# A trunk layer: FFN shift and scale in four pieces of 512 columns, and a reordered opening

**Trace summary.** One profiled execution on the slowest core, in us unless ns is written; L12 is line 12 of the kernel. 1 busy time (PEld: TensorE's weight loads), 2 busy tenths in 40 slices (PEclk: granted clock), 3 DMA queues, 4 the chain that ended last, 5 costly groups with the idle time before them and its releaser, 6 DMA issues.

```text
span 778.7 us, 12557 instructions
## 1 busy us (share of the span) xinstructions
PE 749.1 (96%) x4754; PEld 677.3 (87%) x4754; DVE 488.0 (63%) x784; ACT 282.0 (36%) x496; POOL 76.3 (10%) x119
## 2 busy tenths in 40 slices
PE   4899998999799999999999999999999999999997
PEld 2589997789678878999999999999999988778785
DVE  3653555786866988575555565555555667856754
ACT  5533522121223287433233233232332423346443
POOL 4230023122111801000000000000000000000000
PEclk9999999999899999999999999999999999999999
DMA  9963119684478431231222212222222146653662
GB/s 305 360 174 112 55 38 249 164 184 124 160 242 266 163 100 55 80 110 55 81 80 80 81 54 81 81 62 82 72 81 81 54 155 200 212 173 125 214 210 89
DMA packets 98813, 104.07 MB, mean 134 GB/s; under 512 B 6919, under 2 KB 79783, under 8 KB 98647
## 3 DMA queue, kind: packets, MB, share of 16 engines
q1 hardware_dynamic: 93287, 91.64, 38.5%
q0 software_dynamic: 3632, 10.20, 4.8%
q10 hardware_dynamic: 1856, 1.71, 0.8%
HBM read 100.75 MB, written 2.80 MB: 133 GB/s over the span
## 4 chain that ended last, share of the span: by engine, by line
PE 86%; DVE 6%; issue 3%; ACT 2%; DMA 1%; SPq 0%; POOL 0%; DVEq 0%; ACTq 0%; POOLq 0%
PE PAIR L1877 48%; PE PAIR L2092 24%; PE PAIR L1896 4%; PE PAIR L1866 3%; PE PAIR L1825 1%; PE PAIR L1812 1%; DMA POSC<-in_pos_col_dram 1%; PE PAIR L1948 1%; ACT WHI L996 1%; DVE WLO L1258 1%; PE PAIR L2048 1%; DVE XE L1486 1%; DVE T L1676 0%; DMA RAW<-in_w_in_dram 0%; PE PAIR L1842 0%
## 5 line engine op out<-in xcount | busy, mean ns | idle before, releaser
L1877 PE MATMUL PAIR<-Hhi,WHI 128*128 128x320 f32 x904 | 213.0, 312 | 3.1 <-DVE MODROW L1301 2.4
L1877 PE MATMUL PAIR<-Hhi,WLO 128*128 128x320 f32 x904 | 211.0, 309 | 0.0
L1877 PE MATMUL PAIR<-Hlo,WHI 128*128 128x320 f32 x904 | 210.9, 310 | 0.0
L1877 PEld LDWEIGHTS PAIR<-Hhi,WHI 128*128 128x128 f32 x904 | 152.6, 188 | 6.2 <-DVE MODROW L1301 4.0
L1877 PEld LDWEIGHTS PAIR<-Hlo,WHI 128*128 128x128 f32 x904 | 152.8, 188 | 0.0
L1877 PEld LDWEIGHTS PAIR<-Hhi,WLO 128*128 128x128 f32 x904 | 152.6, 188 | 0.0
L1258 DVE TENSOR_TENSOR WLO<-RAW,WHI 128x1024 fp32r<-128x1024 f32 (+1 forms) x69 | 83.9, 1224 | 32.9 <-ACT WHI L996 28.2
L1191 ACT ACTIVATE UP<-PAIR 128x128 f32<-128x128 f32 x132 | 36.5, 350 | 146.9 <-PE PAIR L1877 146.9
L1741 DVE TENSOR_SCALAR CV<-UP,FW 128x642 f32<-128x642 f32 x44 | 24.4, 555 | 99.0 <-ACT UP L1191 99.0
L1745 DVE SCALAR_TENSOR_TENSOR CV<-UP,FW,CV 128x642 f32<-128x642 f32 x88 | 78.1, 888 | 11.1 <-DVE CV L1741 1.4
L996 ACT ACTIVATE WHI<-RAW 128x1024 fp32r<-128x1024 f32 (+1 forms) x69 | 71.6, 1048 | 10.7 <-DMA RAW<-in_w_in_dram 9.4
(11 more groups left out here) (276 smaller groups left out, 898.9 us busy)
## 6 DMA issues: line engine op xcount, KB each, us to landing
RAW<-in_ffn_up_dram SPq DMA_DIRECT2D x44, 512.0 KB, 3.8
RAW<-in_ffn_down_dram SPq DMA_DIRECT2D x44, 512.0 KB, 4.2
RAW<-in_w_in_dram SPq DMA_DIRECT2D x20, 512.0 KB, 7.6
RAW<-in_ada_w_dram SPq DMA_DIRECT2D x20, 512.0 KB, 4.7
WLOA<-in_ada_w_dram SPq DMA_DIRECT2D x16, 512.0 KB, 6.8
HALL<-in_ada_w_dram SPq DMA_DIRECT2D x10, 512.0 KB, 10.5
RAW<-in_w_out_dram SPq DMA_DIRECT2D x10, 512.0 KB, 6.3
X<-in_x_sample_dram POOLq DMA_DIRECT2D x4, 512.0 KB, 6.7
```

What stands on the lines that cost most here:

```text
L1877: last = pe.matmul(t[:, 512 * half:512 * half + HALF], w[:, n_or_slot, cols(k)], h[:, k, HALF * half:HALF * half + HALF], start=(k == 0 an ...
```

**Old kernel.**

| what | before |
|---|---|
| time, median of 3 | 779.68 us (779.37 to 782.33) |
| profiled execution's own time | 780.89 us |
| its span in the trace | 778.7 us |
| TensorE matmul busy | 749.1 us (96%) |
| TensorE weight load busy | 677.3 us (87%) |
| VectorE busy | 488.0 us (63%) |
| ScalarE busy | 282.0 us (36%) |
| GpSimd busy | 76.3 us (10%) |
| moved by DMA | 104.07 MB, mean 134 GB/s |

**Computes.**

```python
def trunk_layer(x, cond, st, norm_g, ada_w, ada_b, w_in, ...):
    mod = (jax.nn.silu(cond) @ ada_w + ada_b).reshape(cond.shape[0], N_MOD, 1, D_MODEL)
    sh1, sc1, gt1, sh2, sc2, gt2 = [mod[:, i] for i in range(N_MOD)]
    h = rms_norm(x, norm_g[0]) * (1 + sc1) + sh1
    y, st = mixer_sublayer(h, st, w_in, ...)      # mLSTM, spatial gate, pooling, short convolution
    x = x + gt1 * rms_norm(y, norm_g[1])
    h = rms_norm(x, norm_g[2]) * (1 + sc2) + sh2
    a = dwconv_centred(h @ ffn_up, ffn_conv)
    val, gate = jnp.split(a, 2, axis=-1)
    y = (jax.nn.silu(gate) * val) @ ffn_down
    return x + gt2 * rms_norm(y, norm_g[3]), st
```

**Patch.** The FFN's shift and scale columns come in four blocks of 512 columns instead of eight of 256: the first ahead of the rounds, then one each in rounds 0, 2 and 4; the modulation row of the first gate is in round 7. The pooling sums are computed in the round of the tile `cc` as before, but between the round's B and its C, no longer behind its C. In the opening the fifth x tile is normalised and transposed earlier, the modulation pieces 6 and 7 are loaded ahead of the first feature weights, the order of the first partial tiles and of the splits is another, eight warming matmuls stand where five stood, and the first tile's products wait for the high part, the low part and the low weights one by one. GpSimd fetches the first gate's rows after the third unit of the mLSTM instead of before the first. TensorE's scores wait for the previous unit's score product.

```diff
--- before.py
+++ after.py
@@ -59,11 +59,11 @@
 
 
 HEAD_STEPS = [("pos", 0), ("xp", 1), ("xs", 0), ("xp", 2), ("xs", 1), ("xt", 0), ("xp", 3), ("xs", 2), ("xt", 1), ("ar", 0),
-              ("ar", 1), ("xs", 3), ("xt", 2), ("ar", 2), ("ar", 3), ("ad", 0), ("xp", 4), ("xt", 3), ("consts", 0), ("xs", 4),
-              ("ar", 4), ("ar", 5), ("rows", 0), ("split", 1), ("xt", 4), ("ar", 6), ("ar", 7), ("ad", 1), ("warm", 3),
-              ("rows", 1), ("mod", 0), ("ar", 8), ("warm", 5), ("fa", 0), ("ar", 9), ("fb", 0), ("ar", 10), ("fa", 1),
-              ("fb", 1), ("ar", 11), ("ad", 2), ("split", 3), ("fa", 2), ("fb", 2), ("ar", 12), ("fc", 0), ("ar", 13),
-              ("rows", 2), ("ar", 14), ("ar", 15), ("ad", 3), ("fa", 3), ("rows", 3), ("mod", 1), ("fb", 3), ("fc", 1),
+              ("ar", 1), ("xp", 4), ("xs", 3), ("xt", 2), ("ar", 2), ("ar", 3), ("ad", 0), ("xs", 4), ("xt", 3), ("consts", 0),
+              ("ar", 4), ("ar", 5), ("rows", 0), ("xt", 4), ("split", 1), ("ar", 6), ("ar", 7), ("ad", 1), ("warm", 3),
+              ("rows", 1), ("mod", 0), ("warm", 8), ("ar", 8), ("fa", 0), ("ar", 9), ("fa", 1), ("ar", 10), ("fb", 0),
+              ("ar", 11), ("fb", 1), ("ad", 2), ("split", 3), ("fa", 2), ("fb", 2), ("ar", 12), ("fa", 3), ("ar", 13),
+              ("rows", 2), ("fc", 0), ("ar", 14), ("fc", 1), ("ar", 15), ("ad", 3), ("fb", 3), ("rows", 3), ("mod", 1),
               ("fc", 2), ("fc", 3)]
 HEAD_STEPS += [(kind, k) for k in range(4, 8) for kind in ("fa", "fb", "fc")]
 FIRST = {"fa": ("q", 0), "fb": ("q", 1), "fc": ("k", 0)}
@@ -82,13 +82,10 @@
         mine, other = i % 2, (i + 1) % 2
         steps += [("prep", i + 1), tile, ("B", i + 1)]
         STEP_PAIR[tile] = mine
-        if i < 8:
-            steps.append(("rows", 4 + i))
-            steps.append(("ad", 5 + i) if i < 7 else ("ada", 4))
-            STEP_PAIR[steps[-2]] = STEP_PAIR[steps[-1]] = other
-        else:
-            steps.append(("p2", 4))
-            STEP_PAIR[("p2", 4)] = other
+        for s in {0: [("rows", 4), ("ad", 5)], 2: [("rows", 5), ("ad", 6)], 4: [("rows", 6), ("ad", 7)], 6: [("rows", 7)],
+                  7: [("ada", 4)], 8: [("p2", 4)]}.get(i, []):
+            steps.append(s)
+            STEP_PAIR[s] = other
         steps.append(("C", i))
         if tile[0] == "cx":
             steps.append(("pl", tile[1]))
@@ -100,10 +97,11 @@
     return steps
 
 
+SUMS_BEHIND = {1 + ROUNDS.index(("cc", j)): j for j in range(2)}
 MIX_STEPS = [("q", 0), ("q", 1), ("k", 0), ("k", 1), ("consts", 1), ("v", 0), ("v", 1), ("v", 2), ("kt", 0), ("kt", 1), ("gi", 0),
              ("gf", 0), ("gv", 0), ("gv", 1), ("mx", 0), ("mx", 1), ("gu", 0), ("ct", 0), ("gu", 1)] + mixer_rounds()
 
-AD_BLOCKS = [range(4 * i, 4 * i + 4) for i in (0, 2, 1, 3)] + [range(24 + 2 * i, 26 + 2 * i) for i in range(8)]
+AD_BLOCKS = [range(4 * i, 4 * i + 4) for i in (0, 2, 1, 3)] + [range(24 + 4 * i, 28 + 4 * i) for i in range(4)]
 PLAN = HEAD_STEPS + MIX_STEPS
 FEATURE = {"q": Q0, "k": K0, "o": O0, "gu": GU0, "pz": PZ0, "cb": CB0, "cc": CC0, "cx": CX0}
 
@@ -633,7 +631,7 @@
                 n += 1
             goal[at_] = n
         for at_ in range(len(HEAD_STEPS)):
-            goal[at_] = HEAD_UNITS + sum(at_ >= HEAD_STEPS.index(step) for step in (("split", 1), ("mod", 0), ("split", 3), ("mod", 1)))
+            goal[at_] = HEAD_UNITS + sum(at_ >= HEAD_STEPS.index(step) for step in (("split", 1), ("ad", 2), ("split", 3), ("mod", 1)))
         goal[PLAN.index(("C", 8))] = goal[PLAN.index(("C", 9))] = UPTO[("C", 9)] + 1
         goal[PLAN.index(("gf", 0))] = UPTO[("gf", 0)] + RING
         UP_STEP = len(PLAN) + len(PLAN_OUT)
@@ -779,7 +777,7 @@
             load_x(4)
             for dst, src in consts:
                 sp.dma_start(dst, src).then_inc(consts_in, 16)
-            for n in (4, 5, HEAD_UNITS, 6, 7, HEAD_UNITS + 1):
+            for n in (4, 5, 6, 7, HEAD_UNITS, HEAD_UNITS + 1):
                 load(n)
             for n in (8, 9, 10, 11, HEAD_UNITS + 2, 12, 13, 14, 15, HEAD_UNITS + 3):
                 load(n)
@@ -908,9 +906,6 @@
             for n in range(3):
                 spread_weights(n)
 
-            wait_copied(pool, ("mx", 1))
-            gate_rows(0, 4)
-
             wait_copied(pool, ("ct", 0))
             wait_copied(pool, ("kt", 0))
             wait_copied(pool, ("kt", 1))
@@ -933,6 +928,9 @@
                     pool.wait_ge(n_read, m + 1)
                     pool.wait_ge(c_read, states_before(m + 1))
                     spread_weights(m + 3)
+                if m == 2:
+                    wait_copied(pool, ("mx", 1))
+                    gate_rows(0, 4)
             pool.wait_ge(psQ_full, sum(score_fresh(m) for m in range(len(MUNITS))))
             pool.wait_ge(qw_ready, len(CARRY))
             for n in range(2):
@@ -1008,6 +1006,8 @@
                 for k in range(4 * half, 4 * half + 4):
                     scaled_copy(Hhi[:, k, 0:CTX], Y[:, k, 0:CTX], 0, 0, k)
                     scaled_copy(Hhi[:, k, CTX:TOK], Y[:, k, CTX:TOK], 0, 1, k).then_inc(h_hi, 1)
+                    if k == 1:
+                        split_to(HEAD_UNITS + 2)
 
             def mix(s):
                 kind, n = s
@@ -1388,7 +1388,8 @@
                 if kind == "ada":
                     ada(s, n)
                 elif kind == "ad":
-                    take_rows(s, 2 * P, ("rows", n), 512 + 2 * P * (n % 2) if n < 4 else 512)
+                    w = 2 * P if n < 4 else P * len(AD_BLOCKS[n])
+                    take_rows(s, w, ("rows", n), 512 + w * (n % 2) if n < 4 else 512)
                 elif kind == "rows":
                     shift_scale(s)
                 elif kind == "p2":
@@ -1501,6 +1502,8 @@
                     S = XE[:, :, :].rearrange("p (j b) n -> p b j n", b=2)
                     dve.tensor_tensor(S, S, psQ[:, :, c0:c0 + 2 * P].rearrange("p b (j n) -> p b j n", j=2), ALU.mult)\
                         .then_inc(s_ready, 1)
+                    if n in SUMS_BEHIND:
+                        pool_sums(SUMS_BEHIND[n])
                 elif kind == "C":
                     g, d = MUNITS[n]
                     WE = WEB[n % 3]
@@ -1538,8 +1541,6 @@
                                                                 op0=ALU.mult, op1=ALU.add)
                         last.then_inc(c_read, 1)
                         dve.wait_ge(c_read, UPD.index((g, d)) + 1)
-                    if ROUNDS[n][0] == "cc":
-                        pool_sums(ROUNDS[n][1])
                 elif kind == "cx":
 
                     pool_edges(n)
@@ -1647,8 +1648,8 @@
                     dve.wait_ge(h_hi, k + 1)
                     dve.tensor_tensor(Hlo[:, k, :], HNEW[:, k, :], Hhi[:, k, :].bitcast(F32), ALU.subtract)\
                         .then_inc(h_lo, 1)
-                    if k in (0, 5):
-                        split_to(HEAD_UNITS + (4 if k else 2))
+                    if k in (0, 1, 5):
+                        split_to(HEAD_UNITS + (k + 1 if k < 2 else 4))
 
             for at_, s in enumerate(PLAN):
                 if s[0] == "mod":
@@ -1658,7 +1659,8 @@
                     mix(s)
                     split_to(goal[at_])
                     continue
-                split_to(goal[at_])
+                if at_ > PLAN.index(("mod", 0)):
+                    split_to(goal[at_])
                 if s == ("o", 1):
                     chunks_to(3)
                 mix(s)
@@ -1830,7 +1832,7 @@
 
                 wait_copied(pe, ("ad", s[1]))
                 t = wait_free(pe, s)
-                for m in range(2):
+                for m in range(2 if s[1] < 4 else len(AD_BLOCKS[s[1]])):
                     last = pe.transpose(t[:, cols(m)], MODROW[:, cols(m)], IDENT[:, :])
                 last.then_inc(filled[USE[s][0]], 1)
 
@@ -1855,13 +1857,18 @@
 
             def first_tile(s, k):
 
-                pe.wait_ge(h_lo, k + 1)
+                u = UPTO[s] - 1
+                pe.wait_ge(h_hi, k + 1)
                 t = PAIR[USE[s][0]]
                 if k == 0:
                     wait_free(pe, s)
-                    wait_split(pe, UPTO[s] - 1)
-                slot = (UPTO[s] - 1) % RING
+                    pe.wait_ge(hi_split, splits_to[u + 1])
+                slot = u % RING
                 for n, (w, h) in enumerate(((WHI, Hhi), (WHI, Hlo), (WLO, Hhi))):
+                    if n == 1:
+                        pe.wait_ge(h_lo, k + 1)
+                    if n == 2 and k == 0:
+                        wait_split(pe, u)
                     for part in range(2):
                         last = pe.matmul(t[:, 512 * part:512 * part + HALF], w[:, slot, cols(k)],
                                          h[:, k, HALF * part:HALF * part + HALF],
@@ -2018,9 +2025,9 @@
 
                     if not score_fresh(n):
                         return
-                    m, c0 = score_before(n), 2 * P * SCORE_SLOT[n]
-                    if m >= 0:
-                        pe.wait_ge(s_ready, m + 1)
```

(3 more changed lines are left out.)

**After the run.** The kernel now needs 1.4% more time.

The kernel after takes 790.94 us (median of four runs, 789.62 to 792.58) against 779.52 us of the kernel before in the same job: a ratio of 1.0143, with a 95% interval of 1.0108 to 1.0177. It is slower by about 11 us, where a gain of 8 us was forecast. The profiled execution has a span of 790.7 us.

What follows compares the result with a forecast made beforehand. TensorE, busy 96% of the span, was taken to bound the kernel. Terms of -5.5 and -2 (pooling sums, clock), -0.5 (copies), +2 (stall) and -2 us (opening) sum to -8 us: 771.7 us, between 767 and 777.

Steps and rivals of the forecast that it cites:

- the price of the block: Mixer rounds: four weight pieces fill the four slots, so the next tile's weights load late; one stall, +2 us.
- 0.5 us of copies: Mixer rounds: four pieces of 512 columns need fewer VectorE copies than eight of 256; -0.5 us at most.
- The clock's share: Four-piece rounds: stalls might bring a low-clock stretch of their own, counted within the +14 us way to a slower time.
- a loss of 14 us: Four-piece rounds: each stalls 3 to 4 us, with low clock; +14 against -10, about 784 us; slower given 0.06.
- The term of the pooling sums: Mixer rounds: sums ahead of the update remove nearly all waits at the pooling product, -5.5 us, and slow clock, -2 us.
- The opening's term: Opening, to about 45 us: earlier last x tile, no wait for the low part, less three more warming matmuls; -2 us.

**Why the prediction was wrong.**

The main cause: a block of the FFN's shift and scale is now loaded as four weight pieces, through the same ring of four slots as the tiles' weights, and a piece keeps its slot until TensorE has read it. So the weights of tiles that are due right behind a block are loaded too late. In the kernel after three such loads begin only behind the block's products (at 119.62, 160.0 and 190.8 us), and four tiles wait 6.03, 1.08, 4.93 and 5.69 us, 17.7 us together. With eight blocks of 256 columns put back and everything else of the change kept, the kernel takes 0.9852 of the time before (0.9825 to 0.9878); with the four blocks alone added to the kernel before, 1.0176 (1.0145 to 1.0207); with the four blocks' work kept and their pieces kept out of the ring, so that shift and scale are not computed from their weights, 0.9842 (0.9790 to 0.9894).

- **The step that failed is the price of the block, put at one stall of 2 us.** The mechanism was named: the four pieces fill the four slots, and a tile's weights wait for the first piece to be read. Its size was wrong twice. It was counted once, where it meets every tile behind a block: the first tile of all, whose weights go where the first block's first piece lay; the second, whose low part lies under a piece of the second block; the fourth, whose load waits for a piece of the third; and the sixth, which waits for the weights of the eighth. And one stall was put at 2 us, although the forecast named 3.87 us for such a load and the split behind it; it does not say what covers the rest. From release to first product it is 6.9 us (119.62 to 126.48), 8.8 us (159.98 to 168.81) and 7.7 us (190.79 to 198.44), while TensorE has only the rest of the block and the unit's small products left, about 1 to 4 us. In place of +1.5 us (this stall less 0.5 us of copies) the block cost 1.76% alone, about 14 us, and 2.9% on top of the other parts (1.0143 against 0.9852), about 23 us: what the sums and the opening had won, and 11 us more. Added alone it also shortens the waits at the pooling product, from 6.0 to 2.5 us, which hides a part of its price.
- **An order on VectorE made it longer, which was not looked at.** VectorE makes the low parts of the next weights (the loaded weights less their high part) ahead of copying the block's row out of PSUM, and the next tile's PSUM pair is free only after that copy. So a tile waits for weights that are not its own: the sixth tile's own low part was done by 191.3 us, and it started at 198.44 us, behind the low part of the eighth tile's weights and the row copy. With the row copied first the kernel took 1.0080 of the time before (1.0051 to 1.0109), some 5 us less; but 3.7 us came back at the next state products, because VectorE still stopped for the same late weights. With half of the pieces moved to another buffer it was 1.0080 too: the first tile no longer waited, but those loads waited for the block before in the same queue, ahead of the second tile's weights, which then took 7.9 us to land and cost a wait of 3.42 us; and the ninth tile waited 4.19 us behind the block of the first gate, whose four pieces had stayed in the ring.
- **The clock's share was named only as the way to lose.** Behind the long waits the granted clock is 0.81 over 14.7 us, where it was 1.00 in the first rounds of the kernel before. Three tiles took 9.2 to 9.8 us instead of 7.0 to 7.3 us, about 7 us in all. The forecast had put a loss of 14 us, by stalls of 3 to 4 us and their clock, at small odds; the three long stalls measured 4.9 to 6.0 us, and the block alone came to that 14 us, on top of the other parts to more. The Trainium skill, "TensorE: Matmul & The Clock Gate", section "HAM oscillation", tells of a kernel whose TensorE falls back to the slow clock in each wait for a load; the trace agrees for these three tiles.
- **The term of the pooling sums was right.** Forecast -7.5 us with the clock; with the sums alone moved the kernel took 0.9891 of the time before (0.9839 to 0.9943), about 8.5 us less, by the interval between 4 and 13 us. The waits of 6.0 us at the pooling product are gone, and the clock in the rounds is 1.00.
- **The opening's term was about right.** In four profiles with the new opening the first block of the rounds begins at 117.6, 117.8, 118.5 and 118.6 us, in three with the old one at 118.7, 119.6 and 120.3 us: by the means 1.4 us earlier, where 2 us were forecast. The starts scatter by over 1 us, and in a fifth profile with the new opening, that of the kernel with the pieces out of the ring and their loads ahead of the rounds, it is 119.3 us; so this is read from few profiles and not shown to the tenth. TensorE's waits for normalised rows come to 5.3 to 6.1 us in all five and to 7.2 to 8.0 us in the three with the old opening.
- **Without the block the forecast's own sum was -9.5 us, 770.2 us;** the run with eight blocks gives 0.9852 x 779.52 = 768.0 us. The miss lies in the one term, as far as the scatter of the runs lets it be told.

The Trainium skill, "Perfetto Trace Analysis", section "Optimization Strategy", says that a gap which repeats on the engine that should be full can mean that SBUF has no room for the next tile. The trace agrees: the gap came at every tile behind a block, and all but one of 1.84 us went when the pieces left the ring.

**What to carry to other kernels.**

When pieces of a ring are grouped, write down for every load which earlier piece lay in its buffer and when that is read; a group as long as the ring puts the loads that follow, or their splits, behind the group. Price such a load from the release to the consumer's first product, with the splits and copies that stand between (here 7 to 9 us, of which the transfer was 4.4 to 5.4 us; in the kernel before and the variants it was 3.9 to 9 us), and count it at every place where the slots repeat. Look also at what an in-order engine does between: a short copy that frees a PSUM pair belongs ahead of work that waits for a late load (here worth some 5 of the 11 us lost).

**What was not expected of the hardware.**

- The clock after a wait is not told by the wait's length alone. A tile behind a wait of 1.84 us took 8.62 us at a granted clock of 0.83 (the ring free of pieces), one behind 2.53 us took 8.81 us at 0.81 (row copied first), but one behind 2.23 us took 7.30 us at 1.00 (sums alone moved), against 7.04 us of an undisturbed one. What parts these cases was not tried.
- The landing of a load scatters. The first tile's weights, 512 KB that are asked for at the same point of the program, took 4.38 us in the chain of the kernel after and 6.52 us in that with the four blocks alone, and the same stall measured 6.03 and 8.17 us. In the kernels before and after and the six variants the loads into the ring between 115 and 235 us have a median of 6.0 to 7.7 us, and the slowest takes 14 to 25 us. What sets this was not tried.
